# Two stages of an RWKV-7 layer rewritten: from the norm to the first chunk, and the finishing stage with one reciprocal of head rows

## The diff under test

`mix_and_project`: the low-rank weights are multiplied once by their mixing vectors (three DVE operations ahead of the norm, which wait for all seven loads), so `(x + xx*mu) @ w` becomes `x @ w + xx @ (mu*w)`: two runs of eight chunks with 256 output rows, one right behind the norm, the other inside the first weight unit. K comes first, then R, then V (`stored_at` swaps the order of loading). In the first and last unit of K and R both tiles go chunk by chunk, so that ACT and DVE can refill `xm` behind PE. The mixed inputs have whole buffers of eight chunks. The key's squares and head sums move between R's and V's product, their reciprocal and root into V's. `rates`: low-rank and key factor pairs alternate; the scale of K moves to ACT (Identity), memsets to POOL, the first chunk's scan and exponentials move here. `output`: squares go to 20 head rows (`row_sums`), one reciprocal and one root stand for all, `factor` spreads them; the bonus has its own weights (`rkones`); an addition moves to POOL. Layer 0's semaphores are cleared and given back before its tail.

```diff
+        in_layer0.append(True)
         layer0()
+        in_layer0.clear()
+        nc.clear_and_free_semaphores(layer0_sems)
         tail(0, U_OUT)
...
+                        if u in both:
...
+                            for k in range(nk):
+                                chunk_ready(k)
+                                for m in range(2):
+                                    mm = products(m, k)
+                                    if k == nk - 1:
+                                        mm.then_inc(tile_done, 1)
+                                    elif m and u == used[0]:
+                                        mm.then_inc(used[1], 1)
+                            continue
...
+                        def low_products(k, w, x, first, last):
+                            for m in range(2):
+                                for hf in range(2):
+                                    mm = pe.matmul(P[:, low_bank + 2 * m + hf, 0:HT], w[:, k, m * 128:(m + 1) * 128],
+                                                   x[:, k, hf * HT:(hf + 1) * HT], start=first, stop=last)
...
+                        def first_chunk(c):
+                            if c < KC and c not in seen:
+                                seen.append(c)
+                                pe.wait_ge(xx_ready, c + 1)
+                                low_products(c, low_mu, xx, False, c == KC - 1)
+                            pe.wait_ge(xsplit_ready, x0 + c + 1)
...
+                        pe.wait_ge(stage_in, landed)
+                        for k in range(KC):
+                            pe.wait_ge(xn_ready, e * KC + k + 1)
+                            low_products(k, low[0], xn, k == 0, False)
+                        pe.wait_ge(low_scaled, 3)
+                        dense(pe, firsts[0], list(units[0:4]), ws, xm, chunk_ready=first_chunk,
+                              before={firsts[0] + 2: lambda: pe.wait_ge(low_free, 3)},
+                              both=(units[0], units[3]), used=(units[3], chunk_used))
...
+                        key_sums()
...
+                        def heads(j):
+                            src = PROJ[j][2]
+                            for k in range(KC):
+                                act.wait_ge(mixed, j * KC + k + 1)
+                                if j and k < KC - 1:
+                                    act.wait_ge(chunk_used, (KC - 1) * (j - 1) + k + 1)
+                                elif j:
+                                    act.wait_ge(tile_done, firsts[j - 1] + KC)
+                                split_head(act, src[:, k, :], xm[0][:, k, :])
...
+                        dve.wait_ge(stage_in, landed)
+                        for mu, at in ((1, slice(0, 64)), (4, slice(64, 128)), (5, slice(128, 256))):
...
+                            dve.tensor_tensor(low_mu[:, :, at], low[0][:, :, at],
+                                              vec[:, c:c + KC].unsqueeze(2).to_broadcast([128, KC, n]), ALU.mult)\
+                               .then_inc(low_scaled, 1)
                         norm_dve(dve, step, i, xn, V_MIX + KC)
...
+                        low_product(0)
+                        low_product(1)
+                        pe.wait_ge(kk_root, 1)
+                        pe.wait_ge(rows_in_, 16)
+                        for m in range(KC):
+                            key_factors(m)
+                            if m + 2 < KC:
+                                low_product(m + 2)
+                        for n in range(KC, 2 * KC):
+                            low_product(n)
...
+                        mean(0)
+                        mean(1)
+                        pe.wait_ge(const_in[0], 16)
+                        pe.wait_ge(rkones_ready, KC)
                         for m in range(KC):
...
                             if m + 2 < KC:
                                 mean(m + 2)
...
+                            if m == 0:
+                                bonus(0)
+                            row_sums(m)
+                        for m in range(1, KC):
+                            bonus(m)
...
+                        gate(0)
+                        pe.wait_ge(centred, KC)
+                        pe.wait_ge(rows_root, 1)
+                        factor(0)
+                        factor(1)
+                        pe.wait_ge(bonus_ready, KC)
+                        gate(1)
+                        for m in range(2, KC):
+                            factor(m)
+                            gate(m)
...
                         for m in range(KC):
+                            centre(m)
+                        bonus(0)
+                        bonus(1)
...
+                        dve.reciprocal(rows[:, :], rows[:, :]).then_inc(rows_inv, 1)
+                        for m in range(2, KC):
+                            bonus(m)
+                        scale(0)
+                        scale(1)
+                        for m in range(KC):
                             if m + 2 < KC:
...
+                                scale(m + 2)
+                            gate(m)
```

More of the change, by code:

```diff
@@ new lines, in _ @@
+                        for j, (_, dst, _) in enumerate(PROJ):
+                            for u in range(4):
+                                if u == 3 and j < 2:
+                                    heads(j + 1)
+                                for m in (2 * u, 2 * u + 1):
+                                    act.wait_ge(tile_done, firsts[j] + m + 1)
+                                    act.activation(halves(dst[:, m, :]), tile(firsts[j] + m), ACT.Copy)\
+                                       .then_inc(tile_free, 1)
+                                weight_head(act, unit0[j] + u + 2, units, ws)
+                                if j == 1 and u in (1, 2):
+                                    for m in range(4 * u - 4, 4 * u):
+                                        keys(m)
+                                if j == 2 and u == 2:
+                                    act.wait_ge(kk_inv, 1)
+                                    act.activation(inv, inv, ACT.Sqrt).then_inc(kk_root, 1)
@@ new lines, in _ @@
+                        for k in range(KC):
+                            if k + 1 < KC:
+                                difference(k + 1)
+                            mix(0, k)
+                            if k:
+                                rest(0, k - 1)
+                        rest(0, KC - 1)
+                        dve.wait_ge(low_done, 1)
+                        for k in range(KC):
+                            mix(1, k)
+                        for k in range(KC):
+                            rest(1, k)
@@ L1893, in chunks @@
+        def chunks(R, K, V, L, A, N_, twa, start):
             with ExitStack() as ctx:
-                tri = sb(ctx, "tri", [128, 128])
-                level = sb(ctx, "level", [128, 6, CH])
-                ident2 = sb(ctx, "ident2", [128, 64])
-                restart = sb(ctx, "restart", [128, KC, CH + 1])
+                tri = twa[:, 0:128]
+                level = twa[:, 128:512].rearrange("p (l t) -> p l t", l=6)
+                ident2, E, Y, S = (start[n] for n in ("ident2", "E", "Y", "S"))
@@ new lines, in factor, with gate @@
+                        def factor(m):
+                            if m >= 2:
+                                pe.wait_ge(scaled, m - 1)
+                            product((0, 2)[m % 2], from_rows[:, m, :], rows[:, :]).then_inc(factor_done, 1)
+                        def gate(m):
+                            if m >= 2:
+                                pe.wait_ge(gated, m - 1)
+                            product((4, 6)[m % 2], g2[:, m * 128:(m + 1) * 128], tg[:, :]).then_inc(og_done, 1)
+                        mean(0)
@@ L2454, in _ @@
+                        act.wait_ge(rows_inv, 1)
+                        act.activation(rows[:, :], rows[:, :], ACT.Sqrt).then_inc(rows_root, 1)
                     @block.vector
```

514 lines of the change are left out of this document (267 added, 247 removed).

## The program it belongs to

```python
xx = prev_token - x                                   # x: the normed input
xr, xw, xk, xv, xa, xg = [x + xx * mu[j] for j in range(6)]
r, k, v = xr @ wr, xk @ wk, xv @ wv
w = exp(-exp(-softplus(-(w0 + tanh(xw @ w1) @ w2)) - 0.5))
a = sigmoid(a0 + (xa @ a1) @ a2)
g = sigmoid(xg @ g1) @ g2
kk = hs(k * k_k);  kk = kk / max(sqrt(sum(kk * kk)), 1e-12)   # by head
k = k * (1 + (a - 1) * k_a)
o, state = wkv7_scan(state0, hs(r), hs(w), hs(k), hs(v), kk, hs(a))
o = (o - mean(o)) * rsqrt(var(o) + 64e-5) * ln_w + ln_b       # by head
y = ((o + sum(hs(r) * hs(k) * r_k) * hs(v)) * g) @ wo
```

## Baseline

| | us |
|---|---|
| median of 3 runs | 2191.14 (2186.61 to 2192.37) |
| the profiled execution | 2192.04 |
| its span, first to last instruction | 2190.2 |
| of it, from the second layer's start to the first chunk's scores | 978.4 to 1305.6 |
| of it, `output` | 1625.2 to 1697.0 |

### Profiler output for the unedited kernel

The page is one execution under the profiler, slowest core; times in us unless marked ns, Lnnn a source line. Parts: engine busy times, 40 slices in busy tenths (PEclk is TensorE's granted clock), DMA queues, the critical chain, the costliest instruction groups (busy, mean ns, idle before and its releaser), DMA issues. The chain is left out here.

```text
span 2190.2 us, 50130 instructions
## 1 busy us (share of the span) xinstructions
PE 1953.3 (89%) x22715; PEld 1783.5 (81%) x22715; DVE 865.6 (40%) x1193; ACT 644.8 (29%) x1019; POOL 708.6 (32%) x320
## 2 busy tenths in 40 slices
PE   6997796999999999996888869999655999999998
PEld 5995574669999999993887649999323999999998
DVE  2004347755420242427122145654589542024242
ACT  3221344664331332231222212222001433133221
POOL 2410003553344344321222123333532344434432
PEclk9996897999999999997888659999877999999999
DMA  7203961242442222221110000000210232222210
GB/s 214 69 1 112 334 212 59 89 165 97 154 183 98 96 97 95 79 78 38 58 59 20 14 11 4 4 4 4 102 48 0 97 106 88 87 97 96 88 69 40
DMA packets 51870, 184.37 MB, mean 84 GB/s; under 512 B 15238, under 2 KB 25378, under 8 KB 37450
## 3 DMA queue, kind: packets, MB, share of 16 engines
q1 hardware_dynamic: 51658, 181.16, 24.2%
HBM read 173.28 MB, written 16.25 MB: 87 GB/s over the span
## 5 line engine op out<-in xcount | busy, mean ns | idle before, releaser
L293 POOL TENSOR_TENSOR ws_t<-ring,ws_t 128x2048 fp32r<-128x2048 f32 x80 | 368.3, 4603 | 597.0 <-ACT ws_t L266 597.0
L249 PE MATMUL P<-hidh,ws_t 128*128 128x260 f32 x2688 | 436.0, 284 | 10.3 <-DVE hidl L306 10.3
L249 PE MATMUL P<-uh,ws_t 128*128 128x260 f32 x2560 | 417.4, 284 | 6.2 <-DVE ul L362 6.2
L249 PEld LDWEIGHTS P<-hidh,ws_t 128*128 128x128 f32 x2688 | 371.8, 190 | 11.1 <-issue 11.1
L249 PEld LDWEIGHTS P<-uh,ws_t 128*128 128x128 f32 x2560 | 354.7, 190 | 7.3 <-DVE ul L362 6.8
L249 PE MATMUL P<-hidl,ws_t 128*128 128x260 f32 x1344 | 271.7, 284 | 0.0
L249 PE MATMUL P<-ul,ws_t 128*128 128x260 f32 x1280 | 258.5, 284 | 0.0
L266 ACT ACTIVATE ws_t<-ring 128x2048 fp32r<-128x2048 f32 x80 | 152.8, 1910 | 286.4 <-PE P L249 286.4
L249 PEld LDWEIGHTS P<-hidl,ws_t 128*128 128x128 f32 x1344 | 208.0, 189 | 0.0
L249 PEld LDWEIGHTS P<-ul,ws_t 128*128 128x128 f32 x1280 | 197.7, 189 | 0.0
L249 PE MATMUL P<-xmh,ws_mix 128*128 128x260 f32 x768 | 144.1, 308 | 26.5 <-DVE xml L306 26.5
(11 more groups left out here) (347 smaller groups left out, 2999.5 us busy)
## 6 DMA issues: line engine op xcount, KB each, us to landing
ring<-in_weights SPq DMA_DIRECT2D x104, 1024.0 KB, 4.9
ring<-in_rows SPq DMA_DIRECT2D x32, 384.0 KB, 4.5
raw<-in_rows SPq DMA_DIRECT2D x32, 384.0 KB, 4.8
ring<-in_cv_slc SPq DMA_DIRECT2D x64, 128.0 KB, 2.2
full<-in_win_k SPq DMA_DIRECT2D x8, 512.0 KB, 4.0
ring<-in_win_v SPq DMA_DIRECT2D x8, 512.0 KB, 4.2
out_win_k<-in_win_k SPq DMA_DIRECT2D x8, 512.0 KB, 5.9
out_win_v<-in_win_v SPq DMA_DIRECT2D x8, 512.0 KB, 6.6
```

Of the source, the lines that this page charges most:

```text
L249: mm = pe.matmul(P[:, n // 2 % 2 * 4 + 2 * m + hf, 0:HT], w, xs[:, i * nk + k, hf * HT:(hf + 1) * HT], start=first_k and w is wh and xs is xh,
L293: pool.tensor_tensor(ws[:, u % 2, 1, :], ring[:, u % RING, :], ws[:, u % 2, 0, :].bitcast(F32), ALU.subtract).then_inc(wsplit_ready, 1)
```

## Forecast, written ahead of the run

The changed code was taken as a stretch everything later waits for, savings coming off one for one: 40.7 (norm to V) + 33.9 (rates) - 4.1 (finishing) = 70.5 us off the 2190.2 us span; forecast 2121 us, range 2096 to 2136.

## On the chip

New time over old: 0.970, so faster.

The changed kernel takes 2126.6 us (2122.99 to 2127.72) against 2190.63 for the kernel before on the same chip: ratio 0.970, 95% interval 0.968 to 0.972. The forecast was 2121 us, range 2096 to 2136. In a second round of runs it took 2124.6 us, ratio 0.969 (0.968 to 0.971). The profiled execution spans 2126.0 us, where before it was 2190.2.

The account below looks back on a forecast made before the run.

Parts of the forecast that it names:

- The start: Second layer's norm on DVE: begins 8.2 us late behind the loads and three multiplies; bounds 0 and 13.
- the collision: Second layer's start: DVE multiplies with inputs in SBUF don't run beside GpSimd's two operations, so they wait until 993.5.
- Up to V: From the second layer's norm to V's last eviction: V's product ends at 1179.7 against 1220.39, 40.7 us saved.
- the joins: Between K's, R's and V's products: each had cost 19 us while the next input was split; now costed at 0.
- The rates stage: From V's product to the first chunk's scores: 51.3 us against 85.2, 33.9 saved, with TensorE at half clock.
- the handover: From TensorE's last rates pair to first scores: 3.9 us for ACT's end, 0.4 block end, 2.9 for five DVE operations.
- The finishing stage: `output`, after the chunks and samples: 75.7 us against 71.6, so 4.1 lost, taken at half clock.
- The bonuses: Finishing stage: five bonuses in step with DVE, 2.73 us each at half clock.
- The clock goes by how busy TensorE is: Rival: not rows; `rates` pairs run at 0.88 us, time 2108, or 2090 with finishing at full clock; chance 0.2.
- No collision at the start: Rival: the loads come before POOL's first rest at the second layer's start; 8 us less, 2113; chance 0.15.
- the joins don't close: Rival: POOL delays DVE's splits or ACT comes late between big products; 10 to 19 us each, 2141 to 2159; chance 0.1.
- Slower than before: Rival: big products fall to half clock; 24 tiles would add 138 us, 2259; chance 0.02.

## Afterwards

### Why the prediction was right

**The start.** Foretold: the loads in at 988, the multiplies held up by GpSimd until 993.5, the norm 8.2 us late. Measured from the layer's start it began 7.5 us late, with the loads in at about the foretold time; the multiplies did not all wait for both GpSimd operations: the first got in between the two, and it and the second each ended 0.55 us behind the GpSimd operation beside them, which agrees with the prediction that such operations don't run side by side. Moving them took 7.1 us off, which shows the cause. Of that, the trace has 9.93 us of waiting and 7.94 of multiplying in place of some 10.3 of waiting for TensorE; which part is the load's and which the collision's was not tested apart, but the traces bound it. With nothing ahead of it the norm starts 9.01 us after TensorE's first sum of squares, here at 992.21, and the load landed before that, at 991.87: it cost nothing by itself. Three multiplies at 2.42 us would then have ended at 994.29, 2.1 us late; the other 5.4 us are the collision.

**Up to V.** 40.4 to 40.6 us saved against 40.7: the joins cost nothing, and the one named wait is the 2.0 us for the low-rank evictions (1.7 foretold).

**The rates stage.** 32.2 and 31.5 us saved against 33.9. The clock was at half as foretold. Three terms were off: the wait for the table of factors was 2.4 us instead of 3.65 (first pairs at 1185.09, factors at 1187.47); the 22 pairs took 41.4 us instead of 39.4, because the sum took 1.82 a pair from a mixed stretch where two kinds in turn cost 2.03; and the handover took 8.26 instead of 7.2. There ScalarE's exponentials ended 4.6 us after TensorE's last pair, not 3.9 (two scales of 0.81 us stood before the table load, where the sum had one of 0.6), and GpSimd's last multiplication, whose lag was to lie beside the exponentials, ended 0.4 us behind them, at 1233.84.

**The finishing stage.** 6.3 us lost against 4.1, by the mechanism foretold; run by itself it loses 6.6 to 8.0. The bonuses came every 2.95 us instead of 2.73: a pair took 2.07 instead of 1.94 and the turn over DVE 0.88 instead of 0.79. The final rounds came every 5.64 instead of 5.1: again products of two shapes in turn, 2.03 a pair where the sum had 1.74. By themselves these come to some 4 us (five bonuses by 0.22, five rounds by 0.54); that the stage was off by only 2.2 owes something to the clock, which stood at 1.00 for 3.4 us (1594.6 to 1598.0) between bonuses and rounds, and which the sum had at half. That is luck.

**What the sum left out.** Chunks and samples moved by -3.1 and -0.7 us, the rest by +1.0. In the boundaries of the second table the chunks took 315.7 to 319.0 us in the twelve executions and 319.1 before, the rest 492 to 495 and 493.3 before; neither was looked into further. The missed terms of the rates and finishing stages all lie on the side of less gain. In the first profiled execution the shorter chunks and the later start of the layer, 3.1 against 4.2 us, nearly cancelled; the sum had neither.

**The rivals.** *The clock goes by how busy TensorE is* fell: the same products in the same order ran at 0.50 with 64 and 20 rows and at 1.00 with 128, and with only one kind padded the clock fell from full to half while TensorE worked without a gap. In these runs filling the rows changes the clock. Two rows limit that: the chunk products, of 64 rows but two at a time on both halves, ran at 1.00 for 208 us, so it is not the rows of one product; and the bonuses, of 128 rows but with a gap of 0.88 us in every 2.95, stayed at 0.50, so full rows with gaps were not enough there. Whether it is rows or the share of the array in use was not told apart. The Trainium skill ("TensorE: Matmul & The Clock Gate", Part 1) has the gate follow how busy the engine has been; the windows above disagree, as far as busy means not idle. *No collision at the start* fell by 991.87, *the joins don't close* by the two waits. *Slower than before* fell: every product of 46 us kept its pace of 5.77 us a tile.

### What to carry to other kernels

Before a reciprocal or a load is rewritten away, look at the clock of the products around it: a stretch of products with few rows paid double for every pair here, and zeros in the unused rows cost nothing on TensorE and only a larger load. That load must be early enough: begun in the stage it cost 4.56 us of waiting, begun at the layer's start none. Where two engines hand single banks to each other, put the step that frees a bank first in the loop: the swap of two lines took 9.4 us off, more than the whole rewriting of that stage cost. And a small multiply ahead of a norm is not small if GpSimd works on operands in SBUF beside it; here it cost 7 us for 2.4 us of work.

### What the runs showed of the hardware

- Rows: 64-row and 20-row pairs of float32 products stood at a granted clock of 0.50 from 1188.4, 3.3 us after they began behind V's product, to their end (the gapless piece of 23.0 us above; the 40.0 us in the earlier trace rows have a third of 128-row head sums among them); padded with zeros to 128 rows they ran at 1.00. 128-row pairs in turn with 20-row ones were at 0.50 after some 5 us and stayed there for 20. Products of 64 rows, two at a time on both halves, ran at 1.00 for 208 us. What the chip measures to decide this is not shown, only that filling the rows changes it.
- Change of shape: products whose weights have another number of rows or columns than the ones before cost more. 64 x 128 and 20 x 128 in turn start every 2.03 us at half clock against 1.74 for one shape; 128 x 128 and 128 x 20 in turn every 1.03 at full clock against 0.88. So about 0.3 and 0.15 us a change.
- GpSimd and DVE, both with their operands in SBUF: GpSimd's eight products took 1.7 us apiece beside DVE's, of which six were drawn out to 1.67; sixteen on DVE alone took 0.69 apiece. At the start of the layer two DVE multiplies each ended 0.55 us behind the GpSimd operation beside them.
